# Modulation rows laid out by halves of their columns, and the mixing operand's first two quads made ahead of the second sum

### What does this kernel compute?

```python
mod = jax.nn.silu(c) @ w_ada[l] + b_ada[l]
shift_m, scale_m, gate_m, shift_f, scale_f, gate_f = jnp.split(mod[:, None, :], 6, axis=-1)
h = rms_norm(x, norm_mix_g[l]) * (1.0 + scale_m) + shift_m
proj = h @ w_in[l]
q, k, v, xs, z, bmat, cmat, dt_raw = jnp.split(proj, split_at, axis=-1)
```

### Which lines change?

The 64 rows of scale and shift come in another order: before, the whole scale vector (rows 0 to 31), then the whole shift vector; after, the first 1024 columns of scale and of shift (rows 0 to 31), then the second 1024 columns of both. The first sum gives both vectors for quads 0 and 1, the second for quads 2 and 3. ScalarE makes quads 0 and 1 behind the casts of halves 62 and 64. The second sum moves from ahead of half 62 to ahead of half 67. VectorE does rows 60 and 61 after the low part of quad 0 and the scaling of quad 2, and rows 62 and 63 after the low part of quad 1 and the scaling of quad 3.

```diff
@@ ScalarE
                 k = tmp_before("mix") + q
                 act.wait_ge(xr_ready, q + 1)
+                act.wait_ge(mod_scaled, q // 2 + 1)
...
-                if h == 61:
-                    act.wait_ge(mod_ready, 2)
-                    act.wait_ge(mod_scaled, 1)
-                    mix_operand(0)
-                if h == 62:
-                    mix_operand(1)
+                if h in (59, 61):
+                    mix_operand((h - 59) // 2)
             group_done(64)
...
+            his(67, 2)
             mix_operand(2)
-            his(67, 1)
+            his(69, 1)
             mix_operand(3)
+            his(70, 1)
             spill_out(7)
...
-            his(hx + 4, 8)
+            his(hx + 7, 5)
@@ TensorE
-                if n == 62:
-                    ada_sum(1)
...
-            groups("T", "xs", 0, 2, al=al_before("mix"))
+            for n in range(16):
+                if n == 3:
+                    ada_sum(1)
+                half_of("T", "xs", n, al=al_before("mix") if n < 8 else None)
@@ VectorE
                 sl = ADA_ORDER[s]
+                if s < 2:
+                    a = slice(8 * s, 8 * s + 8)
+                    for j in range(2):
+                        ins = dve.tensor_tensor(mod[:, j, a], ps[:, bank, at + 8 * j:at + 8 * j + 8],
+                                                col("b_ada", 16 * ADA_ORDER[j] + 8 * s, 8), ALU.add)
+                    ins.then_inc(mod_ready, 1)
+                    dve.wait_ge(mod_ready, s + 1)
+                    dve.scalar_tensor_tensor(out=mod[:, 0, a], in0=mod[:, 0, a], scalar=1.0, in1=col("mix_g", 8 * s, 8),
+                                             op0=ALU.add, op1=ALU.mult).then_inc(mod_scaled, 1)
+                    dve.wait_ge(mod_scaled, s + 1)
+                    return
...
-                if h == 62:
-                    boundary(1)
-                ada_rows(rows_by(h))
+                ada_rows(min(rows_by(h), 60))
                 if h in (45, 48):
                     q = (45, 48).index(h)
                     token_scaled("mix", q, q + 1)
-                if h == 62:
-                    low_of_ring("mix", 0, 0)
-                    token_scaled("mix", 2, 3)
+            low_of_ring("mix", 0, 0)
+            token_scaled("mix", 2, 3)
+            ada_rows(62)
             low_of_ring("mix", 1, 4)
             token_scaled("mix", 3, 4)
+            ada_rows(64)
+            boundary(1)
             low_of_ring("mix", 2, 8)
             low_of_ring("mix", 3, 12)
@@ layout of w_ada on the host
-    ada = np.concatenate([ada[:, :, :5].transpose(2, 3, 0, 1, 4).reshape(-1, P, 1024),
+    ada = np.concatenate([ada[:, :, :2].transpose(3, 2, 0, 1, 4).reshape(-1, P, 1024),
+                          ada[:, :, 2:5].transpose(2, 3, 0, 1, 4).reshape(-1, P, 1024),
                           ada[:, :, 5].transpose(0, 2, 1, 3).reshape(-1, P, 1024)])
```

More of the change, by code:

```diff
@@ L2087, in ada_mod @@
                 dve.wait_ge(mod_ready, s + 1)
-                if sl in (1, 4):
-                    g = col("mix_g" if sl == 1 else "ffn_g", 0, 16)
-                    dve.scalar_tensor_tensor(out=mod[:, s, :], in0=mod[:, s, :], scalar=1.0, in1=g,
+                if sl == 4:
+                    dve.scalar_tensor_tensor(out=mod[:, s, :], in0=mod[:, s, :], scalar=1.0, in1=col("ffn_g", 0, 16),
                                              op0=ALU.add, op1=ALU.mult).then_inc(mod_scaled, 1)
-                    dve.wait_ge(mod_scaled, 1 if sl == 1 else 2)
+                    dve.wait_ge(mod_scaled, 3)
             def root(v, u, y):
```

### Where does the old version spend its time?

How to read it: one execution, slowest core, us unless ns; L and a number is a source line. 1 busy time by engine, 2 the same in 40 slices (tenths; PEclk the granted TensorE clock), 3 DMA queues, 4 the chain that set the end, 5 groups by cost and what they waited for, 6 DMA issues and landing times.

```text
span 2679.5 us, 41762 instructions
## 1 busy us (share of the span) xinstructions
PE 2634.0 (98%) x16042; PEld 2351.5 (88%) x16042; DVE 1176.1 (44%) x1416; ACT 1251.9 (47%) x1496; POOL 2195.1 (82%) x889
## 2 busy tenths in 40 slices
PE   8999999999999999999999999999999999999998
PEld 8979998898888888888898888989898888888886
DVE  6767767774555564423355246622311111113223
ACT  5445454545444444444653454533544444444444
POOL 7878766786999998899899755866888888889997
PEclk9999999999999999999999999999999999999999
DMA  9997986674666665555455533634555555555553
GB/s 373 385 399 306 389 331 242 249 262 168 232 236 232 238 231 192 173 203 189 172 199 195 191 138 110 235 131 155 190 185 189 188 188 188 188 188 188 196 196 126
DMA packets 101760, 587.40 MB, mean 219 GB/s; under 512 B 11240, under 2 KB 13416, under 8 KB 45200
## 3 DMA queue, kind: packets, MB, share of 16 engines
q1 hardware_dynamic: 93600, 570.07, 57.2%
q10 hardware_dynamic: 8048, 15.74, 1.7%
HBM read 579.46 MB, written 8.40 MB: 219 GB/s over the span
## 4 chain that ended last, share of the span: by engine, by line
PE 85%; DVE 7%; DMA 5%; issue 1%; ACT 1%; SPq 0%; DVEq 0%; ACTq 0%
PE ps L1308 29%; PE ps L1313 15%; PE ps L1325 6%; DMA arena<-ada 5%; PE ps L1267 5%; PE ps L1274 5%; PE ps L1269 5%; PE ps L1356 4%; PE ps L1358 4%; PE ps L1364 4%; PE ps L1330 3%; DVE ps L2053 2%; PE ps L1629 1%; PE ps L1963 1%; PE ps L1938 1%
## 5 line engine op out<-in xcount | busy, mean ns | idle before, releaser
L547 POOL TENSOR_TENSOR w_lo<-raw,w_hi 128x1024 fp32r<-128x1024 f32 x884 | 2194.7, 2498 | 466.5 <-ACT w_hi L570 463.8
L570 ACT CAST w_hi<-raw 128x1024 fp32r<-128x1024 f32 x884 | 923.7, 1051 | 1130.7 <-PE ps L1313 570.5
L1308 PE MATMUL ps<-a_both,w_hi 128*128 128x512 f32 x3328 | 833.4, 392 | 0.0
L1308 PEld LDWEIGHTS ps<-a_both,w_hi 128*128 128x128 f32 x3328 | 598.5, 189 | 107.1
L1313 PEld LDWEIGHTS ps<-a_both,w_lo 128*128 128x128 f32 x3328 | 453.7, 190 | 33.1 <-POOL w_lo L547 0.8
L1313 PE MATMUL ps<-a_both,w_lo 128*128 128x256 f32 x3328 | 464.3, 282 | 0.0
L1267 PE MATMUL ps<-a_both,w_hi 128*128 128x256 f32 x1616 | 405.8, 288 | 8.8 <-issue 3.1
L1269 PE MATMUL ps<-a_both,w_hi 128*128 128x256 f32 x1616 | 398.8, 284 | 0.0
L1267 PEld LDWEIGHTS ps<-a_both,w_hi 128*128 128x128 f32 x1616 | 311.6, 193 | 12.6 <-issue 4.8
L1269 PEld LDWEIGHTS ps<-a_both,w_hi 128*128 128x128 f32 x1616 | 312.0, 193 | 0.4
L2584 DVE TENSOR_TENSOR ps<-ps,work 128x1024 f32<-128x1024 f32 x42 | 51.7, 1232 | 503.8 <-ACT work L936 503.8
(11 more groups left out here) (262 smaller groups left out, 2040.0 us busy)
## 6 DMA issues: line engine op xcount, KB each, us to landing
raw<-stream SPq DMA_DIRECT2D x440, 1024.0 KB, 4.8
arena<-ada SPq DMA_DIRECT2D x185, 512.0 KB, 6.8
work<-ada SPq DMA_DIRECT2D x7, 512.0 KB, 6.6
arena<-memT SPq DMA_DIRECT2D x4, 512.0 KB, 9.7
res<-xT SPq DMA_DIRECT2D x4, 512.0 KB, 13.1
v_spill<-arena ACTq DMA_DIRECT2D x4, 512.0 KB, 3.4
k_spill<-arena ACTq DMA_DIRECT2D x4, 512.0 KB, 7.2
rel_rows<-rel_row ACTq DMA_DIRECT2D x4, 512.0 KB
```

The source lines that it names most:

```text
L547: pool.tensor_tensor(w_lo[:, h % SLOTS], raw_half(h), w_hi[:, h % SLOTS].bitcast(F32), ALU.subtract).then_inc(lo_ready, 1)
L570: act.copy(w_hi[:, base % 4], raw[:, tile_slot, (base % 2) * HALF:(base % 2 + 1) * HALF]).then_inc(hi_ready, 1)
L1308: pe.matmul(acc_two(g + turned)[:, f], w_hi[:, h % SLOTS, cols(k, f)], a_both[:, c0 + k], start=first and k == 0, stop=False, skip_group_c ...
```

### How long did it take before?

| | before |
|---|---|
| measured time, median of 3 | 2679.81 us (2677.04 to 2680.28) |
| span of the profiled execution | 2679.5 us |
| TensorE matmuls busy | 2634.0 us, 98% |
| VectorE, ScalarE, GpSimd busy | 44%, 47%, 82% |
| DMA engines' share busy, 160 to 200 us | 1.01 (404 GB/s) |
| DMA engines' share busy, 200 to 240 us | 0.75 (295 GB/s) |
| granted TensorE clock, 160 to 200 us | 0.96 |

### Faster or slower?

The edit hardly moved the run time (+0.27%).

The changed kernel took 2685.97 us, median of 10 runs (2684.21 to 2687.35). The kernel before took 2678.48 us in 10 runs beside it (2676.33 to 2682.64). The ratio is 1.0027, 95% interval 1.0019 to 1.0035: slower by about 7 us. That lies outside the predicted range of 2673 to 2685 us.

A forecast was written before the change was run, and what follows sets the result against it. The prediction took TensorE to bound this stretch, running half tiles back to back except for its wait at the second sum. Won 8.3 us, given back about 9, net 0 to 1 us slower: 2679.5 us, range 2673 to 2685.

The forecast's parts named there:

- the size of what is won: TensorE's 5.15 us wait for the second modulation sum and late restart: at most 8.3 us, 0.31%, can be won.
- the way it is lost: VectorE stops at row 60, SyncE issues tiles 33 and 34 late, ScalarE casts first; quad 2's low part ready near 219.
- won 8.3, given back in waits of about 9: Whole stretch: 8.3 us gained at the second sum, about 9 lost in new waits; net 0 to 1 us slower.
- The forecast's 0 to 1 us: Net for the whole kernel: 0 to 1 us slower, with work done unchanged.
- slack of VectorE: Late modulation rows of the third sum: later VectorE slack should absorb them; no time charged.
- The forecast's strongest rival: Waits for tiles 33 and 34 shrink to 2 or 3 us, some 6 us stay, 2674 us; no separate chance.

### Why was the prediction wrong?

The forecast was 2679.5 us with a range of 2673 to 2685, most likely no change. The kernel became slower by a factor of 1.0027 (1.0019 to 1.0035), 2685.97 against 2678.48 us.

**The main cause.** The weights of the xs halves came late, because their transfers stand in one program behind modulation rows that VectorE no longer used in time. VectorE stops using the modulation rows at row 60 and waits for ScalarE to make quad 0, 10.20 us in the trace. The rows' ring slots stay taken, and SyncE stands in front of row 64 and can't reach weight tiles 33 and 34, which are behind it in its program. It issues nothing from 182.7 to 197.6 us, the DMA share falls to 0.07 from 192 to 196 us, and tile 33 goes out at 199.4 instead of 189.3 us, tile 34 at 206.5 instead of 195.7. TensorE then waits 3.88 us for tile 33 at half 66, the third half of the xs weights, and 3.72 us at half 68, the first that needs quad 2, which ScalarE makes behind the cast of tile 34. Two runs show it. With those two tiles issued ahead of the rows, and nothing else altered, the kernel took 2679.79 us (ratio to the kernel before 1.0000, 0.9991 to 1.0010). With VectorE using the rows as they land, and SyncE's order left alone, it took 2680.07 us (1.0000, 0.9990 to 1.0009). ScalarE's order has a part in it: with quad 2 made ahead of tile 34's cast, and both tiles still late, the kernel took 2682.80 us (1.0014, 1.0005 to 1.0024).

**Right: the size of what is won.** The forecast said that at most 8.3 us can be won where TensorE had waited for the second sum of modulation rows, ahead of half 62. By half 63 the changed kernel is 8.22 us ahead.

**Right: the way it is lost.** The forecast named the held rows, SyncE's order, both tiles and the cast ahead of quad 2, and put half 68's start near 219 us. It started at 219.55. The moments on the way were close too: rows 60 and 61 used by 199.0 (forecast 201), tile 34 issued at 206.5 (208.5) and cast from 214.1 (landing forecast at 213.5). In part that is luck: tile 34 was issued 2.0 us earlier than forecast and took 7.6 us from issue to cast where the forecast had 5, and the two misses nearly cancel.

**Wrong: the step "won 8.3, given back in waits of about 9".** It set the 8.3 us against the delay up to half 68's start, where TensorE waits for quad 2, and counted nothing behind it. Up to that start 9.87 us were given back, 0.9 more than the forecast's 9. Half 68 and the start of half 69 then ran on a slowed TensorE. The granted clock was 0.50 from 220 to 224 us, which is the 1.2 GHz level, and matmuls followed each other by 0.21 us instead of 0.12. With the wait ahead of half 68 filled with zero matmuls the clock stayed at 1.00, and the stretch from half 68 to half 70's low products took 7.76 instead of 10.24 us. This agrees with the Trainium skill, "TensorE: Matmul & The Clock Gate", Part 1, by which the engine's clock drops to 1.2 GHz when it stands idle and comes back once it has been busy again. So 2.5 us were left out, and what was given back measures 12.43 us, not 9. That the whole kernel gets shorter by them isn't shown: with the wait filled its ratio was 1.0021 (1.0011 to 1.0031), against 1.0027 (1.0019 to 1.0035). The kernel before had such a stretch behind its 5.15 us wait for the second sum (clock 0.63 and 0.52); it was inside the 8.3 us, since they were read from starts of halves and not from the wait alone. The forecast thus took credit for the slow stretch that goes and charged nothing for the one that comes.

**Not every slow stretch costs.** The one at half 66 (0.57) cost nothing: with zero matmuls in the wait ahead of it the clock stayed at 1.00, half 67 was 2.1 us earlier and half 68 started at the same 219.56 us. Half 68 waited for quad 2, and quad 2 for the cast of tile 34, at 214.1 us in both traces.

**What remains.** The forecast's 0 to 1 us plus the 2.5 us of the slow clock make 2.5 to 3.5 us. At the last xs half the changed kernel was 4.2 us late, its span is 4.9 us longer and its median 7.5. Between that half and the end the two traces part by another 0.7 us, as much as TensorE's wait for the folded rows 96 to 111 grew (0.6 to 1.3 us). The forecast had put that term at nothing: slack of VectorE was to absorb the late rows of the third sum. The last 2.6 us lie between traces and medians: the profiled execution of before, at an estimated 2681.5 us, is near the top of its runs (2676.33 to 2682.64). No run here puts a cause to that part, and the range was too narrow for it.

**The forecast's strongest rival** was that tiles land quickly from an emptier queue, TensorE's waits for them shrink to 2 or 3 us and 2674 us result. It did not come true: the waits were 3.88 and 3.72 us. The tiles took 7.4 and 7.6 us from issue to cast, each behind two rows that were issued just ahead of it.

### What carries over to other kernels?

Before an engine's work is put behind a new wait, follow what its old work released: here rows of one stream held ring slots, the slots held an in-order issuer, and the issuer held the weights of another stream. When a wait is moved, compare the starts of the same piece of work on both sides, and give the new wait the slow stretch of TensorE that the old one had. A slow stretch costs only if nothing else holds the next piece of work back. And compare the work between a result and its first use with the chain that the result starts: with all rows in time, the second sum was still 6.3 us ahead of half 68 with 3.3 us of matmuls between, and TensorE waited 3.0 us.

### What was not expected of the hardware?

A wait of 2.35 us, right behind 3.6 us of zero matmuls, was followed by a granted clock of 0.57. In the kernel whose quad 2 was made ahead of a cast, a wait of 2.09 us that ended at 218.10 stood in a stretch of 0.76, with 0.81 in the next 4 us. Both are much shorter than the 5.15 us wait that had a slow stretch behind it in the kernel before.
